# Values projected with tokens on partitions, and an attention stage with its own bank pair per product

**Trace summary.** The page is one execution under the profiler, slowest core; times in us unless marked ns, Lnnn a source line. Parts: engine busy times, 40 slices in busy tenths (PEclk is TensorE's granted clock), DMA queues, the critical chain, the costliest instruction groups (busy, mean ns, idle before and its releaser), DMA issues.

```text
span 751.1 us, 12330 instructions; the slowest of 8 cores (747.2 to 751.1 us)
## 1 busy us (share of the span) xinstructions
PE 694.3 (92%) x3777; PEld 340.7 (45%) x3848; DVE 355.9 (47%) x814; ACT 307.1 (41%) x636; POOL 177.8 (24%) x337
## 2 busy tenths in 40 slices
PE   1579999999999999999999999879999999999983
PEld 0345445644444445544444444334454454445431
DVE  1577446053563551000465666544555555555542
ACT  2574223322222225555556566524333433443331
POOL 2453333011412312000455444410101010101000
PEclk9989999999999999999999999989999999999986
DMA  8941987303286614220066630220112112211201
GB/s 224 279 159 30 137 108 108 57 1 57 34 137 96 94 35 71 32 38 1 5 101 99 102 62 15 68 75 0 57 57 95 74 57 82 87 57 58 85 28 56
DMA packets 25408, 56.73 MB, mean 76 GB/s; under 512 B 2944, under 2 KB 7040, under 8 KB 25344
## 3 DMA queue, kind: packets, MB, share of 16 engines
q0 software_dynamic: 16848, 27.60, 24.6%
q1 hardware_dynamic: 7632, 25.20, 9.7%
q10 hardware_dynamic: 864, 3.15, 1.4%
HBM read 75.13 MB, written 8.39 MB: 111 GB/s over the span
## 4 chain that ended last, share of the span: by engine, by line
PE 83%; issue 4%; DVE 3%; POOL 3%; DMA 3%; ACT 2%; POOLq 0%; DVEq 0%; SPq 0%; ACTq 0%
PE ps L304 45%; PE ps L387 15%; PE ps L423 8%; PE ps L406 7%; DMA sb_mixT<-xh 3%; PE ps L327 2%; POOL sb_regB L972 1%; PE psT L415 1%; PE psT L398 1%; PE ps L341 1%; PE ps L349 1%; ACT sb_regB L562 1%; PE psT L362 1%; PE ps L373 1%; DVE sb_regB L779 1%
## 5 line engine op out<-in xcount | busy, mean ns | idle before, releaser
L304 PE MATMUL ps<-sb_regA,sb_regB 128*128 128x512 bf16 x1745 | 398.7, 380 | 2.5
L304 PEld LDWEIGHTS ps<-sb_regA,sb_regB 128*128 128x128 bf16 x1792 | 171.6, 97 | 200.6 <-issue 3.7
L387 PE MATMUL ps<-sb_wout,sb_mixT 128*128 128x512 bf16 x496 | 117.0, 387 | 3.3 <-DVE sb_mixT L785 2.3
L535 ACT ACTIVATE sb_regB<-ps 128x512 bf16<-128x512 f32 x128 | 75.3, 600 | 105.6 <-PE ps L304 105.0
L961 POOL TENSOR_TENSOR sb_mixT<-sb_mixT,sb_regB 128x512 bf16<-128x512 bf16 x32 | 36.9, 1152 | 177.2 <-DVE sb_regB L764 170.4
L387 PEld LDWEIGHTS ps<-sb_wout,sb_mixT 128*128 128x128 bf16 x512 | 50.1, 99 | 61.2 <-issue 7.0
L535 ACT ACTIVATE sb_mixT<-ps 128x512 bf16<-128x512 f32 x64 | 38.2, 597 | 80.7 <-PE ps L304 80.5
L770 DVE TENSOR_TENSOR sb_mixT<-sb_mixT,sb_regB 128x512 bf16<-128x512 bf16 x32 | 13.6, 425 | 116.6 <-ACT sb_regB L535 116.6
L562 ACT ACTIVATE sb_regB<-psT,sb_regB 128x128 bf16<-128x128 bf16 x128 | 48.1, 456 | 50.6 <-POOL sb_regB L976 50.6
L757 DVE SCALAR_TENSOR_TENSOR sb_regB<-sb_regB,sb_convw 128x512 bf16<-128x512 bf16 x64 | 63.8, 997 | 7.0 <-DVE sb_regB L757 0.5
L736 DVE TENSOR_TENSOR sb_regB<-ps,sb_regB 128x512 bf16<-128x512 f32 x32 | 22.1, 690 | 86.1 <-PE ps L304 86.1
(11 more groups left out here) (86 smaller groups left out, 568.3 us busy)
## 6 DMA issues: line engine op xcount, KB each, us to landing
sb_regB<-w_in POOLq DMA_DIRECT2D x56, 256.0 KB, 6.4
sb_regA<-x SPq DMA_DIRECT2D x16, 512.0 KB, 3.3
out<-sb_regA SPq DMA_DIRECT2D x16, 512.0 KB, 2.7
sb_mixT<-x SPq DMA_DIRECT2D x10, 512.0 KB, 16.2
sb_wout<-w_kv POOLq DMA_DIRECT2D x4, 1024.0 KB, 17.1
sb_wout<-w_out POOLq DMA_DIRECT2D x4, 1024.0 KB, 12.2
sb_mixT<-x ACTq DMA_DIRECT2D x6, 512.0 KB, 17.7
sb_wout<-w_qt POOLq DMA_DIRECT2D x1, 2048.0 KB, 19.1
```

The source lines that it names most:

```text
L304: ins = e.matmul(out=ps[:, :], lhsT=wblk[:, slot, k, :], rhs=hT[:, k, 2 + tg * 512:2 + (tg + 1) * 512], start=(k == 0), stop=(k == 7))
L387: ins = e.matmul(out=psf[BIG[t % NS2][cg]][:, :], lhsT=mixT[:, jc, t * 128:(t + 1) * 128], rhs=wout[:, jc, cg * 512:(cg + 1) * 512], start ...
L535: e.activation(out=out, in_=psf[n % 3][:, 0:width], func=func).then_inc(s_of[g[0]], 1)
```

**Timings so far.**

| what | value |
|---|---|
| median of 3 runs | 751.75 us (750.49 to 752.42) |
| profiled execution | 752.79 us |
| its span on the slowest core (core 0) | 751.1 us |
| TensorE matmul busy | 694.3 us, 92% |
| VectorE / ScalarE / GpSimd busy | 355.9 / 307.1 / 177.8 us |
| TensorE's share of the chain that ended last | 83% |
| mean granted TensorE clock, all cores | 0.978 to 0.98 of full |

**Reference program.**

```python
proj = h @ w_in                     # h = rms_norm(x); 7 parts of 1024 columns
gb, gc, xa, za, u, v, zb = split(proj)
# B: u, v = gelu(u), gelu(v); 8 heads of 128 channels, chunks of 128 tokens
vh  = v.reshape(b, n, 128, 8, 128)
vn  = (vh - mean(vh, -1)) * rsqrt(var(vh, -1) + EPS) * ln_g + ln_b
sp  = einsum("hts,bnshc->bnthc", tril(ws), vn) + bs.T[:, :, None]
bo  = u * sp * silu(zb)
x   = x + concatenate([a, bo]) @ w_out
# cross-attention, 4 heads of 256
q = rms_norm(x) @ w_q;  k, vv = rms_norm(mem) @ w_kv
p = softmax(q @ k / 16);  x = x + (p @ vv) @ w_xo
return rms_norm(x)
```

**Change tried.**

- v is projected with tokens on partitions: hT pieces are the stationary operand and the v weights (a new input w_v, loaded in two halves into space that w_out takes later) move. A unit i is four groups: four heads by 512 tokens, four chunks. The transposes of v are gone; statistics, scale and bias, and the product by the triangular weights read the same buffer, and the scaling is done in place.
- The units of v and u alternate, and v starts ahead of the last zb block. The evictions of M and O go from ScalarE to VectorE, the product with u from VectorE to GpSimd. GpSimd makes scale and bias for 8 pieces at a time instead of 4.
- In the 16 tiles, each product has its own pair of banks: output projection (6, 7), scores (0, 1), product with O (2, 3).
- The first output projection starts after the last u group with one small product still open. In the last tiles the products with O of tiles 12 to 15 are held back and put between the steps of later tiles. The shares of softmax are finished by halves.

```diff
-for _s in range(32):
-    GROUPS += [("zb", _s // 4, _s % 4), FOLD[_s]]
-GROUPS += [(kind, j, tg) for j in range(8) for tg in range(4) for kind in ("v", "u")]
...
+def v_groups(i):
+    return [("v", i, tt) for tt in range(4)]
+def u_groups(i):
+    return [("u", 4 * (i // 4) + hh, i % 4) for hh in range(4)]
+for _j in range(7):
+    GROUPS += zb_groups(_j)
+GROUPS += v_groups(0) + zb_groups(7) + v_groups(1)
+for _i in range(6):
+    GROUPS += u_groups(_i) + v_groups(_i + 2)
+GROUPS += u_groups(6) + u_groups(7)
...
-        def pe_vT(e, s):
-            e.wait_ge(s_of["v"], s + 1)
-            if s < 2:
-                e.wait_ge(s_wct, 1)
-            else:
-                e.wait_ge(s_ab, s - 1)
-                e.wait_ge(s_st4, 4 * (s - 1))
+        def pe_v(e, i):
+            cg, tg = divmod(i, 4)
+            if tg == 0:
+                e.wait_ge(s_wv[cg], 16)
+            for tt in range(4):
+                ps = pe_bank(e, ("v", i, tt))
+                lo = 2 + (4 * tg + tt) * 128
+                for k in range(8):
+                    ins = e.matmul(out=ps[:, :], lhsT=hT[:, k, lo:lo + 128], rhs=wv[cg][:, k, :],
+                                   start=(k == 0), stop=(k == 7))
+                ins.then_inc(s_mm, 1)
+        def pe_sp(e, m):
+            i, hh = divmod(m, 4)
+            j, tg = head(m)
+            e.wait_ge(s_ab, 16 * i + 12 + hh + 1)
+            if m == 0:
+                e.wait_ge(s_rb, 8)
+            if m >= 3:
+                e.wait_ge(s_spt, m - 2)
             for ck in range(4):
-                ins = e.transpose(out=psT[4 + s % 2][:, ck * 128:(ck + 1) * 128],
-                                  in_=gvT[:, s % 2, ck * 128:(ck + 1) * 128], identity=ident[:])
-            ins.then_inc(s_vT, 1)
-        def pe_sp(e, s):
-            e.wait_ge(s_ab, s + 1)
-            if s < 2:
-                e.wait_ge(s_rb, 8)
-            else:
-                e.wait_ge(s_spt, s - 1)
-            for ck in range(4):
-                ins = e.matmul(out=psf[6 + s % 2][:, ck * 128:(ck + 1) * 128], lhsT=Abf[:, s % 2, ck, :],
-                               rhs=WcT[:, s // 4, :], start=True, stop=True)
+                ins = e.matmul(out=psf[SPB[m % 3]][:, ck * 128:(ck + 1) * 128],
+                               lhsT=gv[i % 2][:, ck, hh * 128:(hh + 1) * 128], rhs=WcT[:, j, :], start=True, stop=True)
             ins.then_inc(s_sp, 1)
         def pe_s1(e, t, cg):
-            if t >= 3:
-                e.wait_ge(s_xa2, 2 * (t - 3) + cg + 1)
+            if t >= 1:
+                e.wait_ge(s_xa1, 2 * (t - 1) + cg + 1)
             if t % 4 == 0 and cg == 0:
-                e.wait_ge(s_b, 29 + t // 4)
-            for jc in range(16):
+                e.wait_ge(s_b, 4 * (4 + t // 4) + 4)
+            for n, jc in enumerate((8, 9, 10, 11, 12, 13, 14, 15, 0, 1, 2, 3, 4, 5, 6, 7)):
                 if t == 0 and cg == 0 and jc % 4 == 0:
                     e.wait_ge(s_wout[jc // 4], 16)
-                ins = e.matmul(out=psf[BIG[t % NS2][cg]][:, :], lhsT=mixT[:, jc, t * 128:(t + 1) * 128],
-                               rhs=wout[:, jc, cg * 512:(cg + 1) * 512], start=(jc == 0), stop=(jc == 15))
+                ins = e.matmul(out=psf[S1B[cg]][:, :], lhsT=mixT[:, jc, t * 128:(t + 1) * 128],
+                               rhs=wout[:, jc, cg * 512:(cg + 1) * 512], start=(n == 0), stop=(n == 15))
             ins.then_inc(s_s1, 1)
...
-            for n in range(1, NT + 2):
-                if 1 < n < NT:
-                    if n == 2:
-                        e.wait_ge(s_spt, 32)
-                    pe_s1(e, n, 0)
-                if 0 <= n - 2 < NT:
-                    pe_PT(e, n - 2)
-                if 0 <= n - 1 < NT:
-                    pe_xT(e, n - 1)
-                if n < NT:
-                    pe_s1(e, n, 1)
-                if 0 <= n - 1 < NT:
-                    pe_scores(e, n - 1)
-                if 0 <= n - 2 < NT:
-                    pe_out(e, n - 2)
+            pe_s1(e, 1, 0)
+            pe_xT(e, 0)
+            pe_s1(e, 1, 1)
+            pe_scores(e, 0, 0)
+            pe_scores(e, 0, 1)
+            for n in range(2, NT - 1):
+                pe_s1(e, n, 0)
+                pe_PT(e, n - 2)
+                pe_xT(e, n - 1)
+                pe_s1(e, n, 1)
+                pe_scores(e, n - 1, 0)
+                pe_scores(e, n - 1, 1)
+                if n < NT - 2:
+                    pe_out(e, n - 2, 0)
+                    pe_out(e, n - 2, 1)
+            pe_s1(e, 15, 0)
+            pe_xT(e, 14)
+            pe_s1(e, 15, 1)
+            pe_scores(e, 14, 0)
+            pe_scores(e, 14, 1)
+            pe_out(e, 12, 0)
+            pe_xT(e, 15)
+            pe_PT(e, 13)
+            pe_out(e, 12, 1)
+            pe_scores(e, 15, 0)
+            pe_PT(e, 14)
+            pe_scores(e, 15, 1)
+            pe_out(e, 13, 0)
+            pe_out(e, 13, 1)
+            pe_PT(e, 15)
+            pe_out(e, 14, 0)
+            pe_out(e, 14, 1)
+            pe_out(e, 15, 0)
+            pe_out(e, 15, 1)
...
             for j in range(8):
+                if j == 7:
+                    pe_v(e, 0)
                 for tg in range(4):
                     pe_group(e, "zb", j, tg)
                     pe_fold(e, FOLD[ringno(j, tg)])
-            for j in range(8):
-                for tg in range(4):
-                    s = ringno(j, tg)
-                    pe_group(e, "v", j, tg)
-                    pe_group(e, "u", j, tg)
-                    if s >= 3:
-                        pe_sp(e, s - 3)
-                    if s >= 1:
-                        pe_vT(e, s - 1)
-            e.wait_ge(s_of["u"], 32)
-            e.wait_ge(s_of["v"], 32)
+            pe_v(e, 1)
+            for i in range(7):
+                for hh in range(4):
+                    pe_sp(e, 4 * i + hh)
+                    pe_group(e, "u", *head(4 * i + hh))
+                if i < 6:
+                    pe_v(e, i + 2)
+            pe_group(e, "u", *head(28))
+            pe_group(e, "u", *head(29))
+            pe_sp(e, 28)
+            pe_group(e, "u", *head(30))
+            pe_sp(e, 29)
+            pe_group(e, "u", *head(31))
+            pe_sp(e, 30)
             e.wait_ge(s_a, 32)
             pe_s1(e, 0, 0)
-            pe_sp(e, 29)
-            pe_vT(e, 31)
+            pe_sp(e, 31)
+            e.wait_ge(s_of["O"], 16)
...
+        def act_norm(e, i, lo, hi):
+            for q in range(lo, hi):
+                tt, hh = divmod(q, 4)
+                if q == lo or q == 8:
+                    e.wait_ge(s_n4, 2 * i + q // 8 + 1)
+                piece = gv[i % 2][:, tt, hh * 128:(hh + 1) * 128]
+                e.activation(out=piece, in_=piece, func=AF.Identity, scale=rs4[:, i % 2, q:q + 1],
+                             bias=nmr[:, i % 2, q:q + 1]).then_inc(s_ab, 1)
...
+        def dve_fold(e, g):
+            kind, a, b = g
+            n = GNO[g]
+            if g == ("M", 0, 0):
+                e.wait_ge(s_gx, 16)
+            if g == ("O", 0, 0):
+                e.wait_ge(s_a, 32)
+            e.wait_ge(s_mm, n + 1)
+            if kind == "M":
+                ins = e.tensor_scalar(out=km[:, a, b * 512:(b + 1) * 512], in0=psf[n % 3][:, :], scalar1=gx[:, a:a + 1],
+                                      scalar2=None, op0=ALU.mult)
+            else:
+                ins = e.tensor_copy(out=vo[:, a, b * 512:(b + 1) * 512], in_=psf[n % 3][:, :])
+            ins.then_inc(s_of[kind], 1)
...
+        def dve_stats(e, i, tt):
+            par = i % 2
+            e.wait_ge(s_of["v"], 4 * i + tt + 1)
+            if i >= 2 and tt == 0:
+                e.wait_ge(s_mv, 16 * (i - 1))
+                e.wait_ge(s_n4, 2 * (i - 1))
+            for hh in range(4):
+                e.bn_stats(out=stt[:, par, 4 * tt + hh, :],
+                           in_=gv[par][:, tt, hh * 128:(hh + 1) * 128]).then_inc(s_st4, 1)
+            e.wait_ge(s_st4, 16 * i + 4 * tt + 4)
+            for hh in range(4):
+                e.bn_aggr(out=mvv[:, par, 4 * tt + hh, :], in_=stt[:, par, 4 * tt + hh, :]).then_inc(s_mv, 1)
...
+            for b in range(2):
+                e.wait_ge(s_E, 4 * t + 2 * b + 2)
+                e.reciprocal(out=rden[:, t % 2, 2 * b:2 * b + 2], in_=den[:, t % 2, 2 * b:2 * b + 2]).then_inc(s_rd, 1)
+                e.wait_ge(s_rd, 2 * t + b + 1)
+                for h in (2 * b, 2 * b + 1):
+                    e.tensor_scalar(out=Pb[:, t % 2, h * 256:(h + 1) * 256], in0=Pb[:, t % 2, h * 256:(h + 1) * 256],
+                                    scalar1=rden[:, t % 2, h:h + 1], scalar2=None, op0=ALU.mult).then_inc(s_P, 1)
...
+        def pool_u(e, m):
+            j, tg = head(m)
+            mix = mixT[:, 8 + j, tg * 512:(tg + 1) * 512]
+            e.wait_ge(s_of["u"], m + 1)
+            e.tensor_tensor(out=mix, in0=mix, in1=gub[:, m % 2, :], op=ALU.mult).then_inc(s_bu, 1)
+        def pool_wout(e, g):
```

(198 more changed lines are left out.)

214 lines of the change are left out of this document (80 added, 134 removed).

**Outcome.** Faster: a run takes 4.6% less time than it did.

The kernel after the change takes 716.74 us (median of 4 runs, 716.26 to 717.29), against 751.81 us before: a ratio of 0.9536 (0.952 to 0.9553), or 35.1 us less.

The account below looks back on a forecast made before the run. TensorE was taken to bound the kernel, busy 92% of the span. Gains of 12.3 + 6 + 2 + 6.5 + 6 = 33 us, less 3 to 4 us, gave 722 us, range 713 to 733.

Parts of the forecast that it names:

- the three places: Stage of v and u, start of the tiles, and last tiles: where TensorE was to work less, wait less or keep its clock.
- The transposes of v: Stage of v and u: the 128 transposes of v go away, saving 12.3 us of TensorE.
- The start of the tiles: Waits for the last gating product and first cast tile vanish, 6 us; first half projection without its wait, 2 us more.
- The last tiles: Held-back products fill gaps, 6.5 us; scores and last product, without pauses ahead, return from half clock, 6 us.
- The 3 to 4 us taken off: Deducted from the summed gain for a gap staying around the last softmax and a stretch still at half clock.
- The way to the other side: GpSimd's queue delays the triangular product 4 to 5 us in each of 8 units, ending near 756 us; slower 0.03.

**Why the prediction was right, and which terms of its sum were off.**

The forecast was 722 us in a range of 713 to 733; the kernel took 716.7 us against 751.8 us before. The direction and the three places were right. The terms missed both ways: the transposes were priced 5 us too high, and a cost of 6.5 us was not seen; that these two cancel is luck.

**The main cause.** TensorE was the bound before and after, and it stopped pausing. Undone piece by piece: with the old order of the last tiles the kernel took 730.6 us (13.9 more); with the old banks and the old start of the tiles as well, 736.3 us (5.7 more); with 128 unread transposes in the stage of v and u as well, 743.5 us (7.2 more); the kernel before took 752.5 us (9.0 more). So the largest part, 19.6 of 35.8 us, is the stage of the 16 tiles, and 13.9 of it is the order of the last tiles with its held-back products. The 7.2 us of the transposes are the only work of TensorE that is gone; the rest, as far as the traces place it, is pauses and the clock behind them. (The kernel after was timed apart from the others; by the ratios to the kernel before, the first step is 12.4 us. Each step is known to some 2 us.)

**The transposes of v: the term that was mis-sized.** The forecast priced the 128 transposes that go away at 12.3 us of TensorE, by the busy time of their row. Put back unread, they cost 6.5 us in the kernel after and 7.2 us in the kernel that has the old tiles as well. The trace shows four of them in 0.22 us, 55 ns each. The busy time counts every matmul with 218 ns, so a group of four covers 0.38 us, and the end of it lies under the next group. The Trainium skill, "TensorE: Matmul & The Clock Gate", section "Wait — 56ns, not 53.3ns?", states 55.6 and 215.7 ns from start to start at the full clock for 128 and 512 columns. The trace agrees, with 0.22 us for four of 128 columns and 3.45 us for sixteen of 512.

**The way through the statistics: a term that was missing.** The forecast took the stage of v and u as saturated apart from the waits that are listed by name, 2.0 us ahead of the triangular product. In the kernel before, v went from the transpose through VectorE, four operations of GpSimd and four of ScalarE back to TensorE. That way took 7.9 us where the order gave it two steps, four groups, with some 7.6 us of TensorE's work. The triangular products came 4.16 us apart for 3.89 us of work, 7.2 us more in 27 steps. When ScalarE no longer waited for the scale and bias, which were still computed but not read, they came 3.90 us apart and the kernel before took 745.9 us instead of 752.4 us, 6.5 us less, with TensorE's work unchanged. The lost time was spread over many steps and stood mostly as "issue" ahead of weight loads, 0.2 to 1.2 us at a time, not as a wait for an engine. The change has the same four engines in that way, but eight groups lie between the projection of a unit and its first triangular product, and TensorE waits 0.7 us in the whole stage.

**The start of the tiles: the size right, one part of it missing.** The forecast had 8 us: 2.3 us of waiting for the last gating product, 3.8 us for the cast of the first tile, and 2 us of clock in the first half projection. Putting the banks and the start of the tiles back cost 5.7 us, with a wait of 3.8 us for the cast. The clock behind that wait, which the forecast left out, took another 1.7 us: 16 matmuls at 5.14 instead of 3.45 us. The banks and the shares by halves were not put back by themselves.

The reason given for the 3.8 us, that a half projection now covers the cast, was incomplete: before, too, a half projection stood between the tile's sum and its transpose. The wait came because the last triangular product (L373) was placed behind three half projections, so the sum and cast stood behind its gating in VectorE's queue, and the transpose of the tile (L398) had to wait for them:

```profile
497.82 0.24 PE ps L373 x4
...
501.82 0.61 PE psT L398 x8
```

The change moves that product ahead of the second half projection. The wait on the last gating product and the clock behind it were not tested by themselves; they are part of the 9.0 us that remained to the kernel before, of which the statistics explain 6.5.

**The last tiles: right.** The forecast had 6.5 us of gaps and 6 us of clock, and putting the old order back costs 13.9 us. Unread matmuls put in its pauses brought 5.3 us of that back, which is the clock; the other 8.6 us are the pauses, 7.9 us by the trace. In the kernel before the same pauses were 6.5 us, as forecast; they are longer where the old order stands beside shares finished by halves.

**The 3 to 4 us taken off: wrong.** The forecast kept them for a gap around the last softmax and a stretch at half clock. Neither stayed, since the 16 matmuls that stand between the last scores and the last transpose of probabilities cover it but for 0.09 us, and the last 32 matmuls ran at 218 ns each.

**The way to the other side** was that GpSimd, with the products by u (1.16 us each) and the statistics in one queue, would hold up the triangular products of each unit by 4 to 5 us. It did hold up VectorE, whose products waited for GpSimd's 25.5 us in 8 waits, but this did not reach TensorE, which waited 0.7 us in the stage of v and u of the kernel after.

The sum as forecast was 12.3 + 8 + 12.5 - 3.5, some 29 us. As measured it is 7.2 for the transposes + 6.5 for the statistics + 2.5 left over + 5.7 for the start of the tiles + 13.9 for the last tiles = 35.8 us, counted from the 752.5 us that the kernel before took beside the experiments. The 2.5 us were not isolated. The trace has a candidate: ahead of the first output projection the kernel before waited 2.3 us and then took 5.30 us for 16 matmuls and 3.45 us for the next 16. The kernel with the tiles and the transposes put back waited 1.3 us and took 7.07 us for the 32, some 2.7 us less in all.

**What to carry to other kernels.**

Price short matmuls that are taken out of a saturated TensorE by their distance from start to start, not by a busy time: 128 of 128 columns were 7 us here and 12.3 us busy. When TensorE is the bound, look for the engines' round trips that just about fit the distance the order gives them; their waits are small, many and labelled as issue, and only a kernel that shortens the round trip shows their price. And where a softmax chain ends a kernel, hold back matmuls whose operands are ready for its pauses: such a pause can be paid twice, once in time and once in the clock behind it.

**What the runs showed of the hardware.**

The clock fell after short pauses, though not after every one. In the kernel with the old order of the last tiles, TensorE paused 2.5 us and 1.5 us with 16 transposes between them, and the next 16 matmuls of 512 columns took 6.02 us; the 16 matmuls behind those took 3.47 us again. The granted clock was 0.59 in the first of these stretches and 1.00 in the second: 1.2 GHz for most of the 6.02 us, and 2.4 GHz behind. The Trainium skill, "TensorE: Matmul & The Clock Gate", section "What's actually happening", gives 1.2 and 2.4 GHz as the two states of the clock gate. The lengths between 3.45 and 6.37 us for 16 matmuls fit a change of level inside them.

The fall also set cores apart. In the kernel with the old tiles and the unread transposes, cores with the same program differed by 7 us, in step with their granted clock. Two of them:

```profile
core 5: 735.2 us, clock 0.991
...
core 7: 742.6 us, clock 0.980
```

The last scores, 16 matmuls, on core 5 and then on core 7:

```profile
711.04 3.61 PE ps L437 x16
```

```profile
715.04 5.96 PE ps L437 x16
```

On both, the same two pauses of 2.1 and 1.0 us lay ahead of these matmuls, and only on core 7 did the clock fall there. On core 7 two stretches of 10 us among the last 32 us ran with a granted clock of 0.66 and 0.67, on core 5 the lowest with matmuls in it was 0.83. The metric takes the slowest core, so it shows the largest of eight such losses, and what a pause costs in the clock can differ from one execution to the next. In the kernel after, without the pauses, the eight cores lie between 712.4 and 714.7 us.
